# Hybrid attention and expert block: output projection in plain float32, and an earlier release of the weight ring

## The chip, the cores and the metric

One core of one Trainium2 chip runs the whole block in one launch. The metric is the device time of that core in microseconds. The kernel before was run three times: median 1216.62 us, from 1216.61 to 1217.84.

## What is computed

The input x has 256 rows of 1024 float32. The part of the reference that matters here:

```
h = rms_norm(x, attn_norm_g[l])
proj = jnp.einsum('bsd,de->bse', h, w_in[l])                 # 1024 x 6400
...                                                          # two attention branches ya, yb; gates g
mix = g[:, :, 0] * ya + g[:, :, 1] * yb
x = x + jnp.einsum('bsd,de->bse', mix, w_out[l])             # 1024 x 1024
x = x + moe_ffn(rms_norm(x, ffn_norm_g[l]), ...)             # router, top 4 of 32 experts
```

An expert has a gate-up matrix of 1024 x 2048 and a down matrix of 1024 x 1024; all 32 are applied, each to the rows that chose it.

## The kernel before, in words

All five engines run hand-written programs that wait for each other through counting semaphores. `P` is 128, `TT` = 2 row tiles (`t`), `KB` = 8 blocks of the inner dimension, `CH` = 512 columns in a dense chunk. There are `N_IN` = 13 chunks of the input weights and `N_OUT` = 2 of the output weights, numbered on as 13 and 14.

**The ring.** `ring` (line 153) has six buffers of 8 x 512 floats in each partition, 2,048 KB each. While the dense projections run, chunk c lies in buffer (c + 1) % 4 (`dense_buf`, line 99), and buffers 4 and 5 take turns as the place of the chunk's rounded part (`hi_buf`, line 104). Later all six, with two extra places made of four tensors that are free by then (line 178: `va`, a half of `gates`, `r_hq`, `tT`), hold chunks of expert weights. Gate-up and down chunks are also 2,048 KB.

**Split products.** ScalarE writes a rounded copy of each chunk (`split_hi`, line 558), VectorE the chunk less that copy over the chunk itself (`split_lo`, line 775). `float32_product` (line 1106) then adds three passes of eight matmuls: rounded times rounded, the rest of the activations (`tT_lo`) times rounded weights, rounded activations times the rest of the weights. The matmuls are of type float32r and 128 x 128 against 512.

**Slots.** The programs of TensorE, VectorE, ScalarE and GpSimd (POOL) go through 29 slots (line 501, 663, 891, 1181). A slot holds one projection unit (a chunk and a row tile, up to slot 25), and the stages of up to four attention items: scores, transposes of the probabilities one slot later (`item_t`), products with the values three slots later (`item_pv`), output four slots later. In even slots ScalarE rounds the next chunk (line 666): chunk 13 in slot 24, chunk 14 in slot 26. VectorE subtracts a chunk in halves (line 904), up to chunk 13.

**The output projection.** Behind the slots ScalarE applies the sigmoid to the gates (line 683), VectorE mixes the branches in four parts (lines 916 to 926), TensorE transposes each part (line 1201), and ScalarE copies it, rounded, from PSUM to `mixT_hi` (line 689), which lies in `r_hq`. VectorE writes the rest of it to `tT_lo` (line 928) and subtracts chunk 14 (line 934). TensorE makes `out_product(t, d)` for (0,0), (1,0), (0,1), transposes of two sums, then (1,1), the other transposes and the router (lines 1226 to 1237). VectorE adds each product to x (`x1_sum`, line 936), which SP has loaded again into `xres`. Then come the router's choice (VectorE, line 950), the gather of the rows for the first two experts and job 0.

**Jobs.** A job is a pair of experts: 12 chunks, of which two are used at once, one for each expert of the pair (64 columns of weights each, side by side in the array; line 1283). Its six slices are four of gate-up and two of down. Each ends with an increment of `slice_done`. There are 16 jobs; more, if an expert has more than 64 rows.

**SP's queue** issues all weight loads in one order, and each waits for the semaphore that frees its place. Behind the dense chunks it goes through the six buffers in the order of their last dense use (line 391), which before is 0, 1, 2, 5, 3, 4: buffer 0 when chunk 11 is done (`proj_mm`), then x again, buffer 1 when chunk 12 is done, the first extra chunk when the mix is made and its first transposes are done, buffers 2 and 5 when `out_mm` is 2, buffers 3 and 4 and the second extra chunk when it is 4. From chunk 8 of job 0 on (line 407) each pair of loads waits for `slice_done`.

## Time and profile before

| | us |
|---|---|
| median of three runs | 1216.62 |
| the profiled execution's own time | 1216.42 |
| its span, first to last instruction | 1214.6 |
| TensorE busy | 1101.3 |
| VectorE busy | 350.3 |
| ScalarE busy | 241.0 |
| GpSimd busy | 73.6 |

The mean granted clock of TensorE is 0.972 of full speed. 442.14 MB were moved, a mean of 364 GB/s. PE is the matmuls, PEld the weight loads beside them; a float32 matmul leaves two records of each, a float32r matmul one. Starts are given in us from the first instruction, and the release of a wait is inferred from the semaphores. A matmul's record goes on until its last result is out, so neighbouring records overlap, and the step between starts is the cost of one.

### The profile page before, as it was taken

What the parts mean: (1) busy time and instruction counts of PE and PEld (TensorE: products, weight loads), DVE (VectorE), ACT (ScalarE), POOL (GpSimd) and SP (SyncE); (2) the same over time, 40 slices, a digit from 0 to 9 for tenths busy, and PEclk for the clock granted to TensorE, in tenths of its full rate; (3) what the DMA queues carried; (4) which work ended last, traced back from release to release, by engine and by line L of the source; (5) the groups of instructions that cost most, each with busy time, mean ns of one, the idle gap of its engine ahead of it and who ended that gap; (6) DMA issues with size and microseconds to landing.
All of it is one profiled execution on the core that took longest, in us unless ns stands there. A gap on an engine that the chain in (4) does not pass through costs nothing.

```text
span 1214.6 us, 13759 instructions
## 1 busy us (share of the span) xinstructions
PE 1101.3 (91%) x5185; PEld 543.9 (45%) x5185; DVE 350.3 (29%) x785; ACT 241.0 (20%) x501; POOL 73.6 (6%) x129
## 2 busy tenths in 40 slices
PE   5989899789998898989899998999998989899988
PEld 4767778673443434343434343434343434343433
DVE  4586664642130303030312121212121212121212
ACT  4476576510100001010101010101010101010101
POOL 4423430000000000000000000000000000000000
PEclk9989999789999999999999999999999999999999
DMA  8554444487899999999999999999999999999994
GB/s 278 205 192 156 164 139 157 178 336 286 336 423 428 424 430 422 431 422 431 424 427 425 428 424 429 424 428 425 427 425 426 427 426 426 425 429 424 427 424 203
DMA packets 55249, 442.14 MB, mean 364 GB/s; under 512 B 4524, under 2 KB 5624, under 8 KB 22104
## 3 DMA queue, kind: packets, MB, share of 16 engines
q1 hardware_dynamic: 52896, 436.23, 86.8%
q0 software_dynamic: 1680, 5.39, 1.7%
q8 instruction: 16, 0.26, 0.1%
q10 hardware_dynamic: 648, 0.19, 0.1%
q14 instruction: 9, 0.07, 0.0%
HBM read 440.69 MB, written 1.10 MB: 364 GB/s over the span
## 4 chain that ended last, share of the span: by engine, by line
DMA 50%; PE 40%; DVE 3%; ACT 3%; issue 1%; SPq 1%; POOL 1%; POOLq 0%; ACTq 0%; DVEq 0%
DMA ring<-in_expert_w_gate_up 49%; PE bank L1288 24%; PE bank L1087 14%; PE bank L1092 1%; SPq L374 1%; DMA ring<-in_w_in 1%; ACT ring_r L566 1%; ACT e L633 1%; PE bank L1312 1%; DVE gates L911 0%; DVE ring_r L781 0%; POOL ss L505 0%; DVE e L849 0%; DVE e L868 0%; POOL rs L506 0%
## 5 line engine op out<-in xcount | busy, mean ns | idle before, releaser
L1288 PE MATMUL bank<-ring,r_k 128*64 128x512 f32 x3040 | 692.5, 608 | 74.5 <-DMA ring<-in_expert_w_gate_up 72.7
L1288 PEld LDWEIGHTS bank<-ring,r_k 128*64 128x64 f32 x3040 | 238.8, 140 | 496.2 <-issue 492.4
L1035 DVE TENSOR_TENSOR xres<-xres,bank 128x512 f32<-128x512 f32 x68 | 46.8, 688 | 527.1 <-PE bank L1087 527.1
L712 ACT ACTIVATE gates<-gates 128x256 f32<-128x256 f32 x64 | 26.4, 412 | 536.7 <-DVE gates L1041 536.7
L1087 PE MATMUL bank<-ring_r,xres_r 128*128 128x512 f32 (+1 forms) x416 | 106.5, 399 | 4.6 <-ACT ring_r L566 3.6
L1087 PEld LDWEIGHTS bank<-ring_r,xres_r 128*128 128x128 f32 x416 | 76.6, 195 | 20.7 <-issue 4.0
L1041 DVE TENSOR_SCALAR gates<-bank 128x256 f32<-128x256 f32 x64 | 27.2, 424 | 185.4 <-PE bank L1288 185.2
L1087 PE MATMUL bank<-pT,yb 128*128 128x128 f32 x544 | 68.9, 287 | 1.0 <-DVE pT L994 1.0
L781 DVE TENSOR_TENSOR ring_r<-ring,ring_r 128x2048 fp32r<-128x2048 f32 (+1 forms) x30 | 66.3, 2214 | 7.8 <-ACT ring_r L566 7.8
L1087 PEld LDWEIGHTS bank<-pT,yb 128*128 128x128 f32 x544 | 67.5, 202 | 1.0 <-DVE yb L963 1.0
L1087 PE MATMUL bank<-r_qb,pT 128*128 128x512 f32 x128 | 63.5, 618 | 1.2 <-DVE xres L1035 0.8
L734 ACT ACTIVATE r_qb<-bank 128x512 f32<-128x512 f32 x32 | 19.1, 597 | 204.0 <-PE bank L1288 204.0
L1087 PE MATMUL bank<-ring_r,tT_r 128*128 128x512 f32 (+1 forms) x240 | 58.9, 388 | 0.0
L566 ACT ACTIVATE ring_r<-ring 128x2048 fp32r<-128x2048 f32 (+1 forms) x30 | 53.9, 1847 | 2.0 <-DMA ring<-in_w_in 1.9
L1087 PEld LDWEIGHTS bank<-ring_r,tT_r 128*128 128x128 f32 x240 | 45.4, 193 | 9.7
L720 ACT ACTIVATE r_k<-bank 128x256 f32<-128x256 f32 x64 | 24.4, 382 | 99.2 <-PE bank L1312 99.2
L1087 PEld LDWEIGHTS bank<-r_qb,pT 128*128 128x128 f32 x128 | 21.7, 189 | 42.5 <-issue 40.9
L1312 PEld LDWEIGHTS bank<-ident,r_qb 128*128 128x128 f32 x128 | 20.2, 204 | 25.9 <-issue 25.1
L1069 DVE TENSOR_TENSOR r_k<-bank,g 128x512 f32<-128x512 f32 x32 | 22.1, 691 | 28.1 <-PE bank L1087 28.1
L633 ACT ACTIVATE e<-e,nmax 128x128 f32<-128x128 f32 x64 | 28.3, 447 | 6.0 <-DVE nmax L858 6.0
L1045 DVE SCALAR_TENSOR_TENSOR gates<-gates 128x256 f32<-128x256 f32 x64 | 27.2, 425 | 6.6
L1312 PE MATMUL bank<-ident,r_qb 128*128 128x128 f32 x128 | 28.9, 307 | 0.0
(180 smaller groups left out, 587.7 us busy)
## 6 DMA issues: line engine op xcount, KB each, us to landing
ring<-in_expert_w_gate_up SPq DMA_DIRECT2D x126, 2048.0 KB, 17.1
ring<-in_expert_w_down SPq DMA_DIRECT2D x64, 2048.0 KB, 17.2
ring<-in_w_in SPq DMA_DIRECT2D x12, 2048.0 KB, 10.0
bt<-bias_line POOLq DMA_DIRECT2D x16, 256.0 KB, 4.0
ring<-in_w_out SPq DMA_DIRECT2D x2, 2048.0 KB, 9.4
xres<-in_x SPq DMA_DIRECT2D x4, 512.0 KB, 3.9
ring<-in_w_in SPq DMA_DIRECT2D x1, 1024.0 KB, 5.1
va<-in_expert_w_gate_up SPq DMA_DIRECT2D x1, 1024.0 KB, 5.3
```

Of the source, the lines that this page charges most:

```text
L566: nc.scalar.activation(ring_r[:, hi_buf(c), kk, 0:w], ring[:, dense_buf(c), kk, 0:w], ACT.Copy).then_inc(w_hi_ready, 1)
L633: last = nc.scalar.activation(e[:, b, m, c0:c1], e[:, b, m, c0:c1], ACT.Exp, bias=nmax[:, b, m, t:t + 1], accum_out=dsum[:, b, m, t:t + 1])
L712: nc.scalar.activation(sigm[:, n % 2, :], gate_c[:, n % 2, :], ACT.Sigmoid, scale=ALPHA).then_inc(sigm_ready, 1)
L720: nc.scalar.activation(actT[:, 2 * n:2 * n + 2, :], Z[n % 2][:, 0:2 * P].rearrange("p (b s) -> p b s", b=2), ACT.Copy).then_inc(actT_ready, 1)
L781: nc.vector.tensor_tensor(ring_r[:, dense_buf(c), kk, 0:w], ring[:, dense_buf(c), kk, 0:w], ring_r[:, hi_buf(c), kk, 0:w].bitcast(F), ALU. ...
L1035: nc.vector.tensor_tensor(xs, xs, Z[t][:, :], ALU.add).then_inc(scat_read, 1)
L1041: nc.vector.tensor_scalar(gate_c[:, n % 2, :], src[:, 0], LIMIT, None, ALU.min).then_inc(gate_ready, 1)
L1045: nc.vector.scalar_tensor_tensor(prod[:, n % 2, :], up_c[:, n % 2, :], 1.0, gate_c[:, n % 2, :], ALU.add, ALU.mult).then_inc(prod_ready, 1)
L1069: nc.vector.tensor_tensor(xgT[:, 4 * b:4 * b + 4, :], XG[b][:, :].rearrange("p (b s) -> p b s", b=4), g2[:, 4 * b:4 * b + 4].unsqueeze(2). ...
L1087: return nc.tensor.matmul(ps, lhsT, rhs, start=start, stop=stop)
L1288: last = nc.tensor.matmul(ps[half, :], lhsT[:, k0 + r, half], chunk_row(m + a, r, c0, first), start=opens and r == 0, stop=closes and r == ...
L1312: last = nc.tensor.transpose(Z[n % 2][:, b * P:(b + 1) * P], act_sb[:, n % 2, b::2], ident[:, :])
```

## The change

- Output products no longer use the split: `out_product` multiplies `mixT`, now kept in plain float32, with the loaded chunk itself, in eight float32 matmuls.
- ScalarE's rounding of chunks 13 and 14, VectorE's subtractions of them and the rest of the mixed activations go, and with them the semaphore `mixT_lo_ready`. ScalarE's copy of the transposed mix stays (`mixT_ready`).
- Buffers 4 and 5 are last used for chunks 12 and 11, so SP's order becomes 0, 5, x again, 1, 4. Half of the second extra chunk (the place `tT`) is loaded ahead of the wait for the mix. Then come the first extra chunk, buffer 2 at `out_mm` 2, buffer 3 at 4, and the other half of the second extra chunk (the place `r_hq`).

```diff
--- before.py
+++ after.py
@@ -108,7 +108,7 @@
 
 def last_dense_use(buf):
 
-    return max(g for g in range(N_DENSE) if buf in (dense_buf(g), hi_buf(g)))
+    return max(g for g in range(N_DENSE) if buf == dense_buf(g) or g < N_IN and buf == hi_buf(g))
 
 
 def first_col(c):
@@ -156,7 +156,7 @@
         tT, tT_lo = sb_both("tT", [P, KB, SEQ])
 
         r_hq, r_hq_r = sb_both("r_hq", [P, TT * D])
-        mixT_hi = r_hq_r[:, :].rearrange("p (k s) -> p k s", k=KB)
+        mixT = r_hq[:, :].rearrange("p (k s) -> p k s", k=KB)
         h = r_hq[:, :].rearrange("p (t n) -> p t n", t=TT)
         qT_a = r_hq[:, :].rearrange("p (b s) -> p b s", b=KB)
         r_k = sb("r_k", [P, TT * D])
@@ -282,7 +282,7 @@
         consts, pool_chain, dve_chain = sem("consts"), sem("pool_chain"), sem("dve_chain")
         line_mm, line_sb = sem("line_mm"), sem("line_sb")
         lam_dots, lam_exps, gains_scaled = sem("lam_dots"), sem("lam_exps"), sem("gains_scaled")
-        mixT_hi_ready, gains_mm = sem("mixT_hi_ready"), sem("gains_mm")
+        mixT_ready, gains_mm = sem("mixT_ready"), sem("gains_mm")
         g1_in = sem("g1_in")
         xsq, xrs, h_ready, hT_mm, xT_lo_ready = (sem(n) for n in ("xsq", "xrs", "h_ready", "hT_mm", "xT_lo_ready"))
         proj_mm, proj_act, proj_dve = sem("proj_mm"), sem("proj_act"), sem("proj_dve")
@@ -291,8 +291,8 @@
             sem(n) for n in ("s_mm", "s_read", "nmax_ready", "exp_ready", "p_ready"))
         pT_mm, pT_ready, o_mm, o_ss, o_rs, o_read = (
             sem(n) for n in ("pT_mm", "pT_ready", "o_mm", "o_ss", "o_rs", "o_read"))
-        sig_g, mix_ready, mixT_mm, mixT_lo_ready, out_mm, x1_ready = (
-            sem(n) for n in ("sig_g", "mix_ready", "mixT_mm", "mixT_lo_ready", "out_mm", "x1_ready"))
+        sig_g, mix_ready, mixT_mm, out_mm, x1_ready = (
+            sem(n) for n in ("sig_g", "mix_ready", "mixT_mm", "out_mm", "x1_ready"))
         x1sq, x1rs, h2_ready, x1T_mm, x1T_ready = (
             sem(n) for n in ("x1sq", "x1rs", "h2_ready", "x1T_mm", "x1T_ready"))
         route_mm, logit_ready, wexp_ready, mask_ready, pos_mm, comb_ready, jobs_ready = (
@@ -382,28 +382,30 @@
                     w, k0, rows = w_dn, (m // 2 - GU_SLICES) * ROWS_DN, ROWS_DN
                 return w[0, bass.ds(ex, 1), k0 * P:(k0 + rows) * P, :].rearrange("a (k p r) n -> p (a k) (r n)", p=P, r=2)
 
-            def load_extra(n):
+            def load_extra(n, b):
                 src = job_chunk(0, RING + n)
-                for b in range(2):
-                    sp.dma_start(extra[n][b], src[:, 0, b * 2 * D:(b + 1) * 2 * D]).then_inc(extra_in[n], 16)
-
-
-            for m in sorted(range(RING), key=last_dense_use):
+                sp.dma_start(extra[n][b], src[:, 0, b * 2 * D:(b + 1) * 2 * D]).then_inc(extra_in[n], 16)
+
+
+            free_first = sorted(range(RING), key=last_dense_use)
+            for m in free_first:
                 if last_dense_use(m) < N_IN:
                     sp.wait_ge(proj_mm, TT * (last_dense_use(m) + 1))
                 else:
                     sp.wait_ge(out_mm, TT * (last_dense_use(m) - N_IN + 1))
                 load(m, job_chunk(0, m))
-                if m == 0:
+                if m == free_first[1]:
                     sp.wait_ge(proj_mm, N_UNITS)
                     for t in range(TT):
                         sp.dma_start(xres[:, t, :], x[0, t * P:(t + 1) * P, :]).then_inc(x_again[t], 16)
-                if m == 1:
+                if m == free_first[3]:
+                    load_extra(1, 1)
                     sp.wait_ge(mix_ready, 2 * TT)
                     sp.wait_ge(mixT_mm, 2)
-                    load_extra(0)
+                    for b in range(2):
+                        load_extra(0, b)
             sp.wait_ge(out_mm, TT * N_OUT)
-            load_extra(1)
+            load_extra(1, 0)
             for m in range(RING + EXTRA, JOB_CHUNKS):
                 sp.wait_ge(slice_done, SLICE_DONE[(m - EXTRA - RING) // 2])
                 load(m - EXTRA, job_chunk(0, m))
@@ -663,7 +665,7 @@
             for s in range(N_SLOTS):
                 if s < N_UNITS:
                     unit_out(s)
-                if s % TT == 0 and s // TT + 1 < N_DENSE:
+                if s % TT == 0 and s // TT + 1 < N_IN:
                     split_hi(s // TT + 1)
                 if is_normed(s - 1):
                     qk_out(s - 1)
@@ -689,9 +691,9 @@
             for t in range(TT):
                 for b in range(2):
                     act.wait_ge(mixT_mm, 2 * t + b + 1)
-                    nc.scalar.activation(mixT_hi[:, 4 * b:4 * b + 4, t * P:(t + 1) * P],
+                    nc.scalar.activation(mixT[:, 4 * b:4 * b + 4, t * P:(t + 1) * P],
                                          TR[t][b][:, :].rearrange("p (b s) -> p b s", b=4),
-                                         ACT.Copy).then_inc(mixT_hi_ready, 1)
+                                         ACT.Copy).then_inc(mixT_ready, 1)
             for d in range(N_OUT):
                 for t in range(TT):
                     act.wait_ge(x1_ready, TT * d + t + 1)
@@ -901,7 +903,7 @@
                     lambda_value()
                 if s in ITEM_AT:
                     item_scores(ITEM_AT[s])
-                if s // TT + 1 < N_DENSE - 1:
+                if s // TT + 1 < N_IN:
                     split_lo(s // TT + 1, (s % TT,))
                 if is_normed(s):
                     norm_scale(s)
@@ -924,14 +926,6 @@
                     nc.vector.tensor_tensor(ga, ga, va[:, t, c0:c1], ALU.mult)
                     link(nc.vector.tensor_tensor(gb, gb, yb[:, t, c0:c1], ALU.mult))
                     nc.vector.tensor_tensor(ga, ga, gb, ALU.add).then_inc(mix_ready, 1)
-
-            for t in range(TT):
-                for b in range(2):
-                    dve.wait_ge(mixT_hi_ready, 2 * t + b + 1)
-                    part = (slice(None), slice(4 * b, 4 * b + 4), slice(t * P, (t + 1) * P))
-                    nc.vector.tensor_tensor(tT_lo[part], TR[t][b][:, :].rearrange("p (b s) -> p b s", b=4),
-                                            mixT_hi[part].bitcast(F), ALU.subtract).then_inc(mixT_lo_ready, 1)
-            split_lo(N_DENSE - 1)
 
             def x1_sum(t, d):
 
@@ -1208,11 +1202,15 @@
             def out_product(t, d):
                 if d:
                     pe.wait_ge(x1_ready, t + 1)
-                float32_product(PROJ[t][:, :], mixT_hi, N_IN + d, t, CH, mixT_lo_ready).then_inc(out_mm, 1)
+                c = N_IN + d
+                pe.wait_ge(dense_in[c % DENSE_RING], 16 * (c // DENSE_RING + 1))
+                for kk in range(KB):
+                    last = mm(PROJ[t][:, :], mixT[:, kk, t * P:(t + 1) * P], ring[:, dense_buf(c), kk, :], kk == 0, kk == KB - 1)
+                last.then_inc(out_mm, 1)
 
             def x1_transpose(t, b):
                 pe.wait_ge(x1_ready, TT * b + t + 1)
-                pe.wait_ge(mixT_lo_ready, 2 * t + b + 1)
+                pe.wait_ge(mixT_ready, 2 * t + b + 1)
                 for kk in range(4 * b, 4 * b + 4):
                     last = nc.tensor.transpose(TR[t][b][:, (kk % 4) * P:(kk % 4 + 1) * P], xres[:, t, block_cols(kk)], ident[:, :])
                 last.then_inc(x1T_mm, 1)
@@ -1223,9 +1221,9 @@
                     last = mm(LG[t][:, 0:NE], x1T[:, kk, t * P:(t + 1) * P], rw[:, kk, :], kk == 0, kk == KB - 1)
                 last.then_inc(route_mm, 1)
 
-            pe.wait_ge(mixT_hi_ready, 2)
+            pe.wait_ge(mixT_ready, 2)
             out_product(0, 0)
-            pe.wait_ge(mixT_hi_ready, 4)
+            pe.wait_ge(mixT_ready, 4)
             out_product(1, 0)
             out_product(0, 1)
             x1_transpose(0, 0)
```

## Rows read from the trace of the kernel before

**Rows 1.** The page: the chain's shares by engine, and the rate in forty slices.
```profile
GB/s 278 205 192 156 164 139 157 178 336 286 336 423 428 424 430 422 431 422 431 424 427 425 428 424 429 424 428 425 427 425 426 427 426 426 425 429 424 427 424 203
...
DMA 50%; PE 40%; DVE 3%; ACT 3%; issue 1%; SPq 1%; POOL 1%; POOLq 0%; ACTq 0%; DVEq 0%
```

**Rows 2.** The chain in order of time, 266 to 334 us: start, length, what.
```profile
266.06 6.01 PE bank L1087 x32
...
274.06 7.02 PE bank L1288 x32
...
306.82 3.77 PE bank L1087 x32
...
326.13 7.04 PE bank L1288 x32
...
333.84 17.39 DMA ring<-in_expert_w_gate_up
```

**Rows 3.** Windows of 272 to 306 us; last columns: granted clock, DMA share, GB/s.
```profile
272.00:274.00 2.00, 1.23 (x9) 0.33 (x6) 0.69 (x1) 1.66 (x2) 0.00 (x0) 1.00 0.91 385
...
274.00:281.00 7.00, 7.00 (x33) 2.21 (x32) 0.00 (x0) 0.00 (x0) 0.00 (x0) 1.00 0.02 8
...
304.00:306.00 2.00, 2.00 (x12) 0.81 (x10) 1.73 (x5) 0.69 (x2) 0.00 (x0) 1.00 0.01 4
```

**Rows 4.** Timeline of SP's queue, 203 to 259 us: start, length, issue.
```profile
203.61 0.35 SPq L374 DMA_DIRECT2D ring<-in_expert_w_gate_up  x1
...
216.20 0.43 SPq L374 DMA_DIRECT2D ring<-in_expert_w_gate_up  x1
...
245.43 12.70 SPq L374 DMA_DIRECT2D ring<-in_expert_w_gate_up  x4
...
258.65 0.67 SPq L388 DMA_DIRECT2D tT<-in_expert_w_gate_up  x1
```

**Rows 5.** Timeline of TensorE in the output projection.
```profile
232.35 3.76 PE L1087 MATMUL bank<-ring_r,r_hq_r 128*128 128x512 f32 x8
...
247.05 1.98 PE L1087 MATMUL bank<-ring_r,tT_r 128*128 128x512 f32 x8
...
250.69 1.11 PE L1217 MATMUL bank<-ident,xres 128*128 128x128 f32 x8
...
251.55 2.09 PE L1087 MATMUL bank<-ring_r,r_hq_r 128*128 128x512 f32 x8
...
257.13 0.63 PE L1217 MATMUL bank<-ident,xres 128*128 128x128 f32 x4
```

**Rows 6.** Windows of 222 to 238 us, with TensorE's granted clock.
```profile
222.00:224.00 2.00, 1.59 (x12) 1.40 (x10) 0.74 (x2) 2.00 (x2) 0.00 (x0) 0.68 0.97 418
...
234.00:236.00 2.00, 2.00 (x6) 1.52 (x6) 2.00 (x2) 0.00 (x0) 0.00 (x0) 0.50 0.93 389
236.00:238.00 2.00, 2.00 (x10) 1.59 (x9) 2.00 (x2) 0.00 (x0) 0.00 (x0) 0.91 1.03 430
```

**Rows 7.** The chain: down projection of job 0, and one scatter between two slices.
```profile
281.08 1.91 PE bank L1087 x4
...
311.28 13.88 PE bank L1288 x64
```

**Rows 8.** The chain in slots 24 and 25.
```profile
209.87 2.58 ACT ring_r L566 x2
...
216.81 0.87 PE bank L1092 x6
```

**Rows 9.** Timeline of the last projection, the rounding, transposes and subtractions.
```profile
214.19 1.12 PE L1087 MATMUL bank<-ring_r,xres_r 128*128 128x256 f32 x8
...
224.87 3.70 ACT L566 ACTIVATE ring_r<-ring 128x2048 fp32r<-128x2048 f32 x2
...
231.58 1.12 PE L1092 MATMUL bank<-ident,gates 128*128 128x128 f32 x4 [0.75 <-DVE gates L926]
...
233.97 4.48 DVE L781 TENSOR_TENSOR ring_r<-ring,ring_r 128x2048 fp32r<-128x2048 f32 x2
```

## The prediction

> **What bounds the kernel now.** I read the page's chain and transfer rates first [rows 1]. Transfers of the expert weights and TensorE make up nearly the whole chain, and from the twelfth of the forty slices on the rate stands at 422 to 431 GB/s. At 425 GB/s a chunk of 2,048 KB (2.097 MB) takes 4.93 us. From there the end is set by bytes, so no product and no split in that stretch matters. What matters is when the stretch begins, and who holds it back.
>
> The chain in order of time [rows 2] answers that: from 266.06 us to the chunk that is waited for at 333.84 us it is made of TensorE's gather, the first expert products (job 0 starts at 274.06) and what follows them. The windows [rows 3] say the same from the other side. The DMA engines are at 0.91 up to 274, then at 0.02 from 274 to 281 and at 0.01 from 304 to 306, although most of the weights are still to be fetched. They are full of buffers, not short of time: eight chunks lie in the ring and the two extra places, and the next load waits for job 0's first slice. The queue of SP [rows 4] shows it too: chunk 0 is issued at 203.61, chunk 1 at 216.20, the four others of the ring from 245.43, the last half of an extra chunk at 258.65. The next issue comes when `slice_done` first rises, near 281. So everything behind 274 hangs on the start of job 0, with the same distance before and after, and the forecast is the shift of that start.
>
> **The change, part by part.**
>
> **1. The four products (in: plain; out: three passes).** A product of before is 24 matmuls. In the third of them, sixteen matmuls lie between 247.05 (where the rest's eight start) and the transposes at 250.69 [rows 5]: 3.64 / 16 = 0.2275 us each, 24 x 0.2275 = 5.46 us. All four run from 232.35 to 257.13, which is 24.78 us. Transposes take 0.86 of it (250.69 to 251.55), which leaves 23.92. Of that 4 x 5.46 = 21.84 is work at full clock and 2.1 is the lower clock: the granted clock is 0.50 (1.2 GHz) from 234 to 236 and 0.91 as a mean of 236 to 238 [rows 6], so it rises at 236.4, that is 4.0 us after the first product began, in which half of the work of 4.0 us was lost.
>
> A plain product is 8 matmuls of float32, 128 rows and 128 columns of weights against 512. The nearest row with many in succession is the down projection [rows 7], 64 records in 13.88 us. There each float32 matmul leaves two records, and two matmuls of 64 columns stand side by side in the array; a pair of records therefore takes 2 x 13.88 / 64 = 0.434 us, and a matmul of the full width, with its two records one behind the other, 0.868. Eight are 6.94 us. The other end comes from full-width float32 itself: two matmuls (4 records) with the changes of tile around them take 1.91 us, 0.955 each, 7.64 a product. Below, I allow 6.86: the last record of such a row outlasts its step by 0.16 us (1.98 for eight steps of 0.2275 in rows 5), and (13.88 - 0.16) / 64 gives 0.429 a step. I take 6.94, since eight and more of the same shape follow one another as in the long row.
>
> New: 4 x 6.94 + 2.0 for the clock = 29.8 us against 23.9, so **+5.9 us** on TensorE. That all of it lies on the path follows from rows 2 and 5: the products run without a gap, and the routing waits for the last. The two ends give +5.5 (6.86) and +8.7 (7.64).
>
> The Trainium skill, "FP8 and Floating Point Precision", section TensorE Precision Notes, says that true float32 goes through the array in four passes; "TensorE: Matmul & The Clock Gate", section Back-to-back issue gap, has 518 cycles for 512 columns. By these, taking every pass alike, four passes instead of three cost 32 x 0.216 = 6.9 us more (an estimate from that page), which speaks against the change more strongly than the rows do, because this trace's rounded passes are slower (0.2275) than that.
>
> **2. The splits that go.** ScalarE rounds two chunks less, VectorE subtracts two less and makes no rest of the mixed activations (four operations, and two of 128x2048).
> - First chunk's rounding: the chain has it at 209.87, 2.58 us [rows 8], ahead of the copy of transposed probabilities and the exponentials of the last attention item. Its transposes start at 216.81. Without it they could start at 216.81 - 2.58 = 214.2. But TensorE's last input projection ends at 214.19 + 1.12 = 215.3 [rows 9], and the transposes are behind it. So the transposes move by 216.81 - 215.3 = **-1.5 us**; the next lateness is TensorE's own. Behind them the attention output, ScalarE's copy, the sigmoid and VectorE's mixing follow in the chain at unchanged lengths. VectorE's half subtractions were in the shadow of those.
> - Second chunk's rounding, 224.87 to 228.57 [rows 9]: it delays copies of the mix, but TensorE doesn't start a product before its own last transposes at 231.58, which wait for VectorE's mixing. Covered: 0. If that cover were gone it would cost up to 1.5 us.
> - VectorE's two subtractions from 233.97 [rows 9] lie beside the first product; its first sum is due at its end. 0.
> Bounds of this part: 0 (if something else holds the last item) to -3.7, a whole rounding (the twin in rows 9).
>
> **3. The loads.** Chunks 4 and 5 and half of an extra chunk are issued with the last projections, two further waits go, and one half chunk (the place of the mix) stays behind the last product. That is 2.5 chunks or 2.5 x 4.93 = 12.3 us of transfer moved from behind 245 to between 204 and 232, where rows 4 show SP idle. Since rows 3 show the DMA engines idle from 274 anyway, I cost it at **0**. What remains behind the products is chunk 3 and half a chunk, 1.5 x 4.93 = 7.4 us, issued near 261.5 and landed near 269, while job 0 then begins near 278.5. On SP the load of x is now behind two chunks instead of one: 9.9 us from 203.6 is 213.5, and x was asked for only after 215.3; nothing is added. No wait is added on SP: those on the mix and the transposes stand behind the new issues. POOL's queue is unchanged.
>
> **4. Everything behind the products** (routing, gather, job 0) keeps its code: 0, save for the clock.
>
> Sum: +5.9 - 1.5 = **+4.4 us**. Against the profiled execution (span 1214.6, own time 1216.42) that is a span of 1219.0 and 1220.8; against the median 1216.62, **1221.0 us**. A measurement of this kernel can tell about 0.2% (2.4 us) from no change.
>
> **The rivals.**
> - **A: the clock favours the new order (0 to +3 us).** The clock had fallen in 222 to 224 while TensorE was busy 1.59 of 2 us [rows 6]. With the last item 1.5 us nearer to the projections it may rise earlier or not fall. That saves up to 2.0 on the first product: +2.4. The gather behind the routing took 6.01 us at the lower clock against 3.77 later [rows 2], another 2.2: +0.2, or 1216.8 us. For it: these shifts are of the size of the effect. Against: the idle stretch while VectorE mixes is as long as before. 0.14.
> - **B: dearer (+6 to +9).** Products at 7.64 (+7.2 in all), or the lost 1.5 not won back (+5.9), or the first product wholly at 1.2 GHz (2 x 6.94, 4.9 more than the 2.0 counted: +9.3 at most). 1224 us. 0.13.
> - **C: faster, through the transfers.** If job 0 or the first slices wait for weights, then what counts is the bytes still to be moved when the products end, and 12.3 us of them are gone: 4.4 - 12.3 = -7.9, 1208.7 us. Its place would be the wait of the first expert product for chunks, at 274; for it speaks that the transfers end at just that moment [rows 3]. It decides if the last chunk lands later than its slice begins, which is not 274 but 274.06 + 3 x 7.02 + 2 x 1.91 = 298.9 (three slices and two products between them, rows 2 and 7), some 25 us after the landing. Against it also the chain from 266 to 333, in which no transfer stands [rows 2]. 0.06.
> - **D: the edit moves nothing**, because products are hidden behind the transfers anyway: 1216.6. It would need a transfer in the chain before 333. 0.03.
>
> **How the numbers follow.** The forecast (+3 to +6) has 0.64. The likeliest time is 1221.0. The range leaves out C, D and the ends of A and B: 1218.1 (A's middle) to 1223.8 (7.64 per product). Slower by over 0.2% (above 1219.05): 0.64 + 0.13 + a third of A = 0.82. Within: the rest of A and D, 0.12. Faster: C, 0.06.
>
> **What would show it.** Right: between two neighbouring out products 6.9 us, not 5.5; the first about 8.9; the last input item's transposes at 215.4; last product ending near 261.5; job 0 starting near 278.5; the idle stretch of the DMA engines ahead of the first reload still there, and longer (from about 271); the first wait for a transfer near 338. Wrong: if the first expert slices wait for a transfer (C), if a product takes under 6 us or over 7.5, if the granted clock stays at 1.00 from 222 to 236 (A), or if job 0 starts before 274 although the products end later.

## The result, and the profile after

The changed kernel's median is 1223.58 us (four runs, 1221.92 to 1224.24), the ratio to the kernel before 1.0066 with a 95% interval of 1.0049 to 1.0083. A second comparison on another occasion gave 1.0058 (1.0045 to 1.0072). It is slower, by 6.0 to 10.1 us by the first interval and 5.5 to 8.8 by the second. The forecast was 4.4, with 3 to 6 around it: the medians lie 7.0 us apart, and 1.0066 means 8.0 us or 1224.6, beyond the upper end of the stated range (1223.8), which the median 1223.58 just keeps. The profiled execution took 1223.12 us with a span of 1221.4, 6.8 more than before.

The page of the changed kernel, rate and chain, beside [rows 1]:

```profile
GB/s 278 195 197 161 159 138 186 319 172 216 323 426 425 426 429 424 428 423 429 423 430 423 430 424 429 424 428 424 429 424 427 425 426 426 426 427 425 428 424 202
...
DMA 49%; PE 41%; DVE 3%; ACT 3%; issue 2%; SPq 1%; POOL 1%; DVEq 0%; ACTq 0%; POOLq 0%
```

The steady stretch is the same, 423 to 430 GB/s. What is new is ahead of it: 319 GB/s in the eighth slice, where 178 stood, and 172 and 216 in the ninth and tenth, where 336 and 286 stood. The transfers were moved forward as the change says.

Its chain in order of time, beside [rows 2, 7, 8]:

```profile
217.31 0.88 PE bank L1086 x6
...
233.19 21.98 PE bank L1081 x48
...
256.12 6.88 PE bank L1081 x16
...
264.51 2.53 PE bank L1081 x21
...
273.06 5.69 PE bank L1081 x32
...
280.75 7.02 PE bank L1286 x32
```

Job 0 begins at 280.75, where it began at 274.06: 6.69 us later, and 6.8 is what the span has grown (1.4 of it lies ahead of mark a of the table below). From there to the last instruction it is 940.7 us here and 940.6 before. So the end did shift with the start of job 0, and the whole question is what happened ahead of it.

SP's queue of the changed kernel, beside [rows 4]:

```profile
204.97 0.82 SPq L374 DMA_DIRECT2D ring<-in_expert_w_gate_up  x2
...
217.75 0.90 SPq L374 DMA_DIRECT2D ring<-in_expert_w_gate_up  x2
218.70 0.49 SPq L387 DMA_DIRECT2D tT<-in_expert_w_gate_up  x1
...
248.34 15.01 SPq L374 DMA_DIRECT2D ring<-in_expert_w_gate_up  x2
263.39 0.43 SPq L387 DMA_DIRECT2D r_hq<-in_expert_w_gate_up  x1
287.81 9.81 SPq L374 DMA_DIRECT2D ring<-in_expert_w_down  x4
```

Two chunks leave at 205, two more and a half at 218, and only one chunk and a half wait behind the last product. The next loads still wait for the first slice, at 287.8. Windows (the last three columns are granted clock, DMA share, GB/s), beside [rows 3, 6]:

```profile
222.00:224.00 2.00, 1.80 (x9) 1.83 (x9) 0.30 (x2) 2.00 (x2) 0.00 (x0) 0.55 0.88 352
...
234.00:236.00 2.00, 2.00 (x4) 0.84 (x3) 0.00 (x0) 0.00 (x0) 0.00 (x0) 0.54 1.00 397
...
266.00:268.00 2.00, 2.00 (x15) 2.00 (x14) 0.77 (x5) 0.32 (x1) 0.00 (x0) 0.64 0.96 410
272.00:274.00 2.00, 1.04 (x8) 0.97 (x5) 1.86 (x11) 0.00 (x0) 0.00 (x0) 0.50 0.17 70
276.00:278.00 2.00, 2.00 (x16) 2.00 (x16) 0.69 (x1) 0.00 (x0) 0.00 (x0) 0.80 0.00 0
280.00:282.00 2.00, 2.00 (x10) 0.62 (x10) 0.00 (x0) 0.67 (x1) 0.00 (x0) 1.00 0.00 0
```

But for some small transfers the DMA engines are idle from 272.3 on, 8.4 us ahead of job 0 and 15.5 ahead of the next issue. Before the change they went idle about when job 0 began, 7 us ahead of the next issue [rows 3]. The clock fell to 1.2 GHz in 222 to 224 as before, and rose at 235.8; it fell again at 266.6, now in the middle of the router's matmuls, and came back only at 276.8, after 10.2 us. In the kernel before it was low from 263.7 to 270.5, 6.8 us:

```profile
262.00:264.00 2.00, 0.44 (x4) 0.32 (x3) 1.33 (x7) 0.32 (x1) 0.00 (x0) 0.92 0.99 426
...
270.00:272.00 2.00, 2.00 (x18) 1.98 (x16) 0.61 (x1) 0.00 (x0) 0.00 (x0) 0.88 1.03 422
```

### The profile page after: what moved, and what is told of

It reads as the page before. It is cut to its first block, busy times and chain, and to the rows that moved or that the text cites. A ratio compares the mean times of both kernels' runs of the same rounds, so it can differ in the third digit from the quotient of the medians.

```text
span 1221.4 us, 13681 instructions
## 1 busy us (share of the span) xinstructions
PE 1106.7 (91%) x5153; PEld 539.4 (44%) x5153; DVE 339.1 (28%) x777; ACT 234.2 (19%) x497; POOL 73.2 (6%) x129
## 4 chain that ended last, share of the span: by engine, by line
DMA 49%; PE 41%; DVE 3%; ACT 3%; issue 2%; SPq 1%; POOL 1%; DVEq 0%; ACTq 0%; POOLq 0%
DMA ring<-in_expert_w_gate_up 48%; PE bank L1286 25%; PE bank L1081 14%; DMA ring<-in_w_in 1%; PE bank L1086 1%; SPq L374 1%; ACT e L635 1%; ACT ring_r L568 1%; PE bank L1310 1%; DVE gates L913 0%; DVE ring_r L783 0%; POOL ss L507 0%; DVE e L870 0%; DVE e L851 0%; POOL rs L508 0%
## 5 line engine op out<-in xcount | busy, mean ns | idle before, releaser
L783 DVE TENSOR_TENSOR ring_r<-ring,ring_r 128x2048 fp32r<-128x2048 f32 (+1 forms) x26 | 57.2, 2204 | 8.2 <-ACT ring_r L568 8.2
L1081 PE MATMUL bank<-ring_r,tT_r 128*128 128x512 f32 (+1 forms) x208 | 51.1, 389 | 0.0
L568 ACT ACTIVATE ring_r<-ring 128x2048 fp32r<-128x2048 f32 (+1 forms) x26 | 46.5, 1839 | 3.3 <-DMA ring<-in_w_in 3.3
L1081 PEld LDWEIGHTS bank<-ring_r,tT_r 128*128 128x128 f32 x208 | 39.4, 194 | 8.3
L1081 PE MATMUL bank<-ring,r_hq 128*128 128x512 f32 x64 | 29.2, 616 | 0.0
## 6 DMA issues: line engine op xcount, KB each, us to landing
tT<-in_expert_w_gate_up SPq DMA_DIRECT2D x1, 1024.0 KB, 16.6
```

The costliest lines, as they stand in the source:

```text
L568: nc.scalar.activation(ring_r[:, hi_buf(c), kk, 0:w], ring[:, dense_buf(c), kk, 0:w], ACT.Copy).then_inc(w_hi_ready, 1)
L783: nc.vector.tensor_tensor(ring_r[:, dense_buf(c), kk, 0:w], ring[:, dense_buf(c), kk, 0:w], ring_r[:, hi_buf(c), kk, 0:w].bitcast(F), ALU. ...
L1081: return nc.tensor.matmul(ps, lhsT, rhs, start=start, stop=stop)
```

## The table that the experiments are read by

Five marks can be read in every timeline: ScalarE's copy of the last gate columns of slot 24 (a), the last attention item's transposes (b), the first output product (c), VectorE's last output sum (d), the first expert product (e). The last column is from e to the last instruction. All in us, worked out from starts in the timelines.

```
kernel                a       a-b    b-c    c-d    d-e    a-e    rest
before             209.51   7.30  15.54  24.98  16.66  64.48  940.6
before_again       210.56   7.31  15.54  24.95  16.66  64.46  940.6
before_third       209.35   7.31  15.54  24.98  16.64  64.47  941.0
changed            210.87   6.44  15.68  30.04  17.65  69.81  940.7
after_again        209.64   6.44  15.69  31.00  17.59  70.72  940.6
after_third        209.03   6.44  15.68  30.08  17.64  69.84  940.5
only_products      208.38   7.31  15.68  30.56  17.63  71.18  941.1
old_load_order     208.15   6.44  15.68  30.01  17.66  69.79  940.9
first_pass_only    209.02   7.30  15.54  10.83  17.65  51.32  939.8
half_round_late    207.99   6.44  15.54  25.42  17.67  65.07  940.6
warm_before        209.08   7.30  15.19  23.10  15.66  61.25  940.8
warm_after         209.91   6.44  15.27  28.62  16.83  67.16  940.6
split_fill_late*   208.39   6.44  15.18  23.08  16.80  61.50  941.6
padded_26          211.21   7.30  b-d 46.26    17.63  71.19   940.8
padded_16          206.87   7.31  b-d 44.09    16.58  67.98   941.3
padded_32          211.18   7.31  b-d 47.51    16.58  71.40   940.9
```

(* split_fill_late_half.) The routing below is the stretch d-e. In the padded kernels fillers stand ahead of the first product, so b to d is given in one (40.52 in the kernel before). The columns agree within some hundredths wherever the code is the same, except the ones in which the clock plays. Mark a does not: it lies between 206.87 and 211.21, whatever the kernel. In part that follows the landing of the first weights (ScalarE's first rounding starts between 12.85 and 16.23 us), and from there to mark a it is another 193.1 to 195.3 us. Between profiles of one kernel this is most of the difference; for the runs without a profile that is not shown.

## The experiments

**The same kernel again, and one part at a time.** after_again is the changed kernel.

> The changed kernel once more, for its spread and a second profile. Theory P (the four products cost 5.1 us more by their own rows, one rounding less gives 0.9 back, the rest of the 6.8 us between the two profiles is where the first load landed and when the clock fell): the products again 6.86 us apart; the start of the last input projection and the length of the router's stretch differ from the first profile by about 1 us either way; time 4 to 7 us above the kernel before. Rival L (the moved loads disturb something, which makes the missing 2.6 us): the same distances upstream and in the router as in the first profile, to 0.2 us.

Ratio 1.0058. The products' sums are 6.77, 6.87 and 7.82 us apart, as in the first profile. Mark a lies 1.2 us earlier than there and within 0.3 of the kernel before: that part of the first difference was no effect of the change. But the routing (d-e) is 17.59 again. For the routing theory P's "either way" was wrong. The products' stretch is 0.96 us longer than in the first profile, because the clock rose 4.8 us behind the first product's start and not 2.9.

only_products:

```diff
-                float32_product(PROJ[t][:, :], mixT_hi, N_IN + d, t, CH, mixT_lo_ready).then_inc(out_mm, 1)
+                c = N_IN + d
+                pe.wait_ge(w_lo_ready, 2 * c + 2)
+                for kk in range(KB):
+                    last = mm(PROJ[t][:, :], mixT[:, kk, t * P:(t + 1) * P], ring[:, dense_buf(c), kk, :], kk == 0, kk == KB - 1)
+                last.then_inc(out_mm, 1)
...
-                    nc.vector.tensor_tensor(ring_r[:, dense_buf(c), kk, 0:w], ring[:, dense_buf(c), kk, 0:w],
+                    nc.vector.tensor_tensor(ring_r[:, dense_buf(c) if c < N_IN else hi_buf(c), kk, 0:w], ring[:, dense_buf(c), kk, 0:w],
```

> The kernel before with only its four output products made plain. The roundings and subtractions for chunks 13 and 14 and for the mix are still made but not used (the subtraction goes to the place of the rounded part), and the loads keep the order of before. Theory P: job 0 starts 5.1 to 5.9 us later than before, counted from the last input projection, the last item's transposes stay where they were; time 1216.6 + 5.5 = 1222. Rival L: the same 5.1 on the products, but less in total than the changed kernel, by 1.5 us or more.

Ratio 1.0048 (1.0035 to 1.0061), 5.8 us. The products alone make the kernel slower by about as much as the whole change does (1.0058, 1.0045 to 1.0072). Their stretch takes 30.56 us against 24.98, and the routing is again longer by 1.0. The timeline of the last projections in only_products, beside [rows 8, 9]:

```profile
208.64 3.71 ACT L566 ACTIVATE ring_r<-ring 128x2048 fp32r<-128x2048 f32 x2
...
212.24 0.86 ACT L643 ACTIVATE pT<-bank 128x384 f32<-128x384 f32 x2
...
215.69 0.88 PE L1092 MATMUL bank<-ident,e 128*128 128x128 f32 x6 [1.50 <-DVE rden L873]
```

With the rounding in place the copy of the probabilities waits until 212.24, and the transposes come 7.31 us behind mark a, as in the kernel before. Without it they come at 6.44. So the dropped rounding is worth 0.87 us, which the intervals of the times can't tell apart.

old_load_order:

```diff
-    return max(g for g in range(N_DENSE) if buf == dense_buf(g) or g < N_IN and buf == hi_buf(g))
+    return max(g for g in range(N_DENSE) if buf in (dense_buf(g), hi_buf(g)))
...
-                if m == free_first[3]:
-                    load_extra(1, 1)
+                if m == free_first[1]:
...
-            load_extra(1, 0)
+            for b in range(2):
+                load_extra(1, b)
```

> The changed kernel with the load order of before: chunks 2, 5, 3, 4 and the whole second extra chunk wait for the output products again. Theory P: the moved loads are worth nothing, so the time equals the changed kernel's within 1 us, and job 0 doesn't wait for a chunk. If the moved loads gave something: slower by up to 12.3 us. Rival L: faster than the changed kernel by 1.5 to 3 us.

Ratio 1.0051 (1.0039 to 1.0064) against 1.0058 (1.0045 to 1.0072): no difference that can be told. The intervals are too wide to exclude rival L's 1.5 us, but the rows do: in the table each distance is the changed kernel's, a-e 69.79 against 69.81. The earlier release of the ring moves neither job 0 nor what is behind it. Rival L falls by the rows.

first_pass_only:

```diff
-                float32_product(PROJ[t][:, :], mixT_hi, N_IN + d, t, CH, mixT_lo_ready).then_inc(out_mm, 1)
+                c = N_IN + d
+                pe.wait_ge(w_hi_ready, 2 * c + 2)
+                pe.wait_ge(w_lo_ready, 2 * N_IN + 2)
+                for kk in range(KB):
+                    last = mm(PROJ[t][:, :], mixT_hi[:, kk, t * P:(t + 1) * P], ring_r[:, hi_buf(c), kk, :], kk == 0, kk == KB - 1)
+                last.then_inc(out_mm, 1)
...
-            split_lo(N_DENSE - 1)
```

> The kernel before with the first of the three passes alone in the output products: the parts of the result that come from the rests of weights and activations are left out, as is the subtraction of chunk 14. 16 of 24 matmuls a product go. Theory P (everything behind the products is a fixed distance from them): the four products take 4 x 1.82 us and up to 2 more for the clock, 14 to 15 us less than before, and the end moves by the same 14 to 15 us: 1202. Rival T (transfers take over once the products are short): the last chunks, asked for behind the products, hold the first job back, and the end moves by less than 12 us.

Ratio 0.9882 (0.9868 to 0.9896), 14.4 us faster. The timeline of the fourth sum and of the first expert product, and two windows (the last columns are clock, DMA share, GB/s):

```profile
242.69 0.68 DVE L938 TENSOR_TENSOR xres<-xres,bank 128x512 f32<-128x512 f32 x1
...
260.34 1.94 PE L1291 MATMUL bank<-ring,r_k 128*64 128x512 f32 x8
```

```profile
263.00:264.00 1.00, 1.00 (x8) 0.40 (x6) 0.00 (x0) 0.00 (x0) 0.00 (x0) 1.00 0.95 385
264.00:265.00 1.00, 1.00 (x6) 0.29 (x4) 0.00 (x0) 0.00 (x0) 0.00 (x0) 1.00 0.15 49
```

The products' stretch shrinks from 24.98 to 10.83, that is by 14.15, and the routing again takes 17.65 us, although the loads that wait for products (five chunks, issued from 237.7 on) now end only near 264, some 4 us after job 0 has begun. No transfer took over, and theory T falls. From a to e it is 13.2 us less: 14.15 less in the products, 1.0 more in the routing. From e to the end it is 0.8 us less than before (939.8). So time on this path comes back at the end within 1 us, in both directions.

**What the clock costs, and why the routing is longer.**

> The kernel before once more, for a second profile. Up to here its single profile has 16.66 us from the last output sum to the first expert product, and all five others have 17.6. Theory K (the granted clock falls at another moment of that stretch from run to run, and the first profile was a lucky one): 17.6 here too, and then none of the 1 us belongs to the change. Rival S (the longer products themselves make the clock fall earlier): 16.7 again.

16.66 us again, so the 1.0 us in the routing belongs to the change; before_third and after_third repeat it.

> A third profile of the kernel before, for the stretch from the last output sum to job 0 (16.66 us twice; 17.6 in all kernels with longer products and in the one with a late half rounding). Theory S (something in the kernel before keeps the clock up longer there): 16.7 again. Theory K (it falls at another moment from run to run): may be 17.6.

> A third profile of the changed kernel, for the same stretch. Theory S: 17.6 again. Theory K: sooner or later a value between 16.6 and 17.6.

16.64 and 17.64. In three profiles of the kernel before the clock falls 6.3 us behind the last sum, when the router is over; in three of the changed one after 3.5, 4.5 and 3.6, while it runs. The next three kernels keep the split products and only lengthen them, with fillers:

```diff
             def out_product(t, d):
                 if d:
                     pe.wait_ge(x1_ready, t + 1)
+                for _ in range((7, 7, 6, 6)[2 * d + t]):
+                    mm(O[:, :], ones[0:96, :], b3[:, 0:CH])
```

(4 and 8 ahead of each in the other two.)

> Split products of before, lengthened by 26 fillers, 7 or 6 ahead of each. If the plain products make the routing longer by their length alone: 17.6 us from the last sum to job 0, the clock falling 3.4 to 4.6 us after the sum, and a time like that of the kernel with only the products changed (1.0048, 1.0035 to 1.0061). If by their kind: 16.65, and about 1 us less in time.

> The same with 16 fillers, 3.4 us. If any change of length moves the fall of the clock: 17.6. If the kernel before is no special case of length: 16.65.

> The same with 32 fillers, 8 ahead of each product, 6.9 us in all. If any change of length moves the fall of the clock: 17.6 us from the last sum to job 0. If the kernel before is no special case of length: 16.65.

With 26 the ratio is 1.0064 (1.0050 to 1.0078) and d-e is 17.63; with 16 and with 32, one execution each (1217.86 and 1225.30 us), d-e is 16.58. By the rows padded_26 and only_products are equally long (a-e 71.19 and 71.18), yet their ratios are 1.0064 and 1.0048: two comparisons can differ by 2 us where the rows show nothing. Router and gather on TensorE in padded_26, whose last sum begins at 264.77:

```profile
266.12 4.64 PE L1087 MATMUL bank<-rw,r_k 128*128 128x32 f32 x32
...
274.37 6.09 PE L1087 MATMUL bank<-pT,yb 128*128 128x128 f32 x32 [0.96 <-DVE pT L994]
```

The window of padded_26 in which the clock falls:

```profile
268.00:270.00 2.00, 2.00 (x15) 2.00 (x14) 0.77 (x5) 0.32 (x1) 0.00 (x0) 0.69 1.01 434
```

The same of padded_16, whose last sum begins at 258.27:

```profile
259.62 3.76 PE L1087 MATMUL bank<-rw,r_k 128*128 128x32 f32 x32
...
267.00 5.92 PE L1087 MATMUL bank<-pT,yb 128*128 128x128 f32 x32 [0.96 <-DVE pT L994]
```

And the window of padded_16 in which it falls:

```profile
264.00:266.00 2.00, 0.26 (x5) 0.21 (x5) 1.90 (x7) 0.32 (x1) 0.00 (x0) 0.61 1.01 426
```

The clock falls at 268.8, 4.0 us behind the sum and inside the router, or at 264.4, 6.2 behind it and after the router. In the first case the router's 32 records take 4.64 us in place of 3.76, and the gather 0.2 more. It is the length of what stands ahead that decides, not the kind of product, and not simply "longer": by b-d, 3.6 and 7.0 us more leave 16.6, 5.7 more and 14.2 less give 17.6, and so does the kernel with the late half rounding, in which the transposes come 0.9 earlier.

The early fall is only half of it. In every kernel with 17.6 the clock stays low for 10.2 us of this stretch, in every one with 16.6 for 6.8 us, and where in the stretch the loss falls doesn't matter: in the first profile of the changed kernel the router took 5.07 us and the gather 0.3 less than before, in after_again (fall at 4.5) the router took 4.19 and the gather 0.5 more. Both have 17.6. What fixes the moments at which the clock changes relative to the code stays open.

warm_before and warm_after fill TensorE's idle time with bf16 matmuls:

```diff
+            def keep_busy(ps, n):
+                for _ in range(n):
+                    mm(ps[:, :], ones[0:96, :], b3[:, 0:CH])
...
                 for b in range(2):
+                    keep_busy(PROJ[1], (8, 7, 5, 4)[2 * t + b])
                     pe.wait_ge(mix_ready, 2 * t + b + 1)
```

(and 2 ahead of each of the last two value products, 9 and 3 ahead of the routing's waits for the mask and for h2.)

> The kernel before with idle time of TensorE filled by bf16 matmuls whose result nobody reads: 2 ahead of each of the last two value products, 8, 7, 5 and 4 ahead of the four waits for a part of the mix, 9 and 3 in the routing. Theory K: the granted clock stays at 1.00 through the mix and the routing, the first output product takes 5.5 us, not 7.5, the stretch from the last sum to job 0 is 14.4 us, not 16.7 to 17.6; in all 4 to 5 us faster, 1212.5. Rival: the filling delays the transposes of the mix and the routing by as much as the clock gives; no gain.

> The changed kernel with the same filling. Theory K: 4 to 6 us faster than the changed kernel, that is about 1218.5, and still 5 us slower than the kernel before with the filling, since the products' own price stays: 6.86 against 5.46, four times, less 0.9.

In warm_before 4 to 5 us were expected and a time of 1212.5. The median is 1213.91 against 1215.30, and the ratio 0.9991 (0.9979 to 1.0003) is not told from no change: that forecast missed. The rows did more of what was expected, if not all (16.7 to 14.4 us in the routing was expected, 15.66 came). TensorE in warm_before:

```profile
231.57 2.09 PE L1087 MATMUL bank<-ring_r,r_hq_r 128*128 128x512 f32 x8
233.51 1.98 PE L1087 MATMUL bank<-ring_r,tT_r 128*128 128x512 f32 x8
...
256.01 3.76 PE L1087 MATMUL bank<-rw,r_k 128*128 128x32 f32 x32
...
264.39 4.01 PE L1087 MATMUL bank<-pT,yb 128*128 128x128 f32 x32 [0.21 <-DVE pT L994]
...
270.33 7.09 PE L1301 MATMUL bank<-ring,r_k 128*64 128x512 f32 x32
```

The first product's passes run at full pace from the start (1.94 us to the next, where the step was 3.56), and the gather takes 4.01 us in place of 6.01. From a to e it is 61.25 us, 3.2 less than before. warm_after has 67.16, 2.7 to 3.6 less than the changed kernel. The times: 0.9991 for warm_before, where the 3.2 us of the rows would give 0.9974, just outside its interval, and 1.0022 (1.0011 to 1.0033) for warm_after, which is 4.4 us below the changed kernel's 1.0058 of another occasion. In the first the rows promise more than the time gives, in the second less; why is not shown. The clock still fell for a while in the routing of both, in spite of the fillers. By the rows 5.9 us lie between the two kernels, 4.7 of them in the stretch from a to d: that is the change at full clock, four products at 1.4 less 0.9.

**What held the last attention item.** half_round_late moves half of chunk 13's rounding behind the sigmoid, with its subtraction:

```diff
-                    split_hi(s // TT + 1)
+                    split_hi(s // TT + 1, (0,) if s // TT + 1 == N_IN else (0, 1))
...
                         nc.scalar.activation(gates[:, t, :], gates[:, t, :], ACT.Sigmoid).then_inc(sig_g, 1)
+                    split_hi(N_IN, (1,))
...
-                if s // TT + 1 < N_DENSE - 1:
+                if s // TT + 1 < N_DENSE - 1 and s != N_UNITS - 1:
...
+            split_lo(N_IN, (1,))
             split_lo(N_DENSE - 1)
```

> The kernel before with the second half of chunk 13's rounding moved behind the sigmoid on ScalarE, and its subtraction behind the mix on VectorE. Nothing is left out. If the whole rounding in slot 24 is what held the last item by 0.86 us (7.30 against 6.44 from ScalarE's copy of the last gates to the item's transposes), half of it (1.85 us) ends before the value products are done and costs nothing: 6.44 here too, and 0.9 us faster than before, which the rows show more surely than the time. Rival: the late half holds up the third pass of the first product, and the gain is given back.

The timeline:

```profile
208.25 1.90 ACT L566 ACTIVATE ring_r<-ring 128x2048 fp32r<-128x2048 f32 x1
...
210.97 0.87 ACT L643 ACTIVATE pT<-bank 128x384 f32<-128x384 f32 x2 [0.82 <-PE bank L1089]
...
214.43 0.87 PE L1094 MATMUL bank<-ident,e 128*128 128x128 f32 x6 [0.63 <-DVE rden L874]
```

Half of the rounding costs nothing, as expected: the copy of the probabilities waited 0.82 us for TensorE even so, and the transposes come at 6.44. But the time is 0.9999 (0.9989 to 1.0008). The table shows the gain of 0.87 more than spent again: 0.44 in the first product, where the clock rose 4.9 us behind its start and not 4.0, and 1.0 in the routing.

value_product_early puts TensorE's value product of slot 24 ahead of its projection:

```diff
             for s in range(N_SLOTS):
+                if s == N_UNITS - 2:
+                    item_pv(ITEM_AT[s - PV_LAG])
                 if s < N_UNITS:
                     project(s)
...
-                if s - PV_LAG in ITEM_AT:
+                if s - PV_LAG in ITEM_AT and s != N_UNITS - 2:
```

> The changed kernel with TensorE's value product of slot 24 moved ahead of that slot's projection, so that ScalarE's copy of the last-but-one probabilities no longer waits for it. In the changed kernel the copy waits 2.62 us for TensorE, and the last item's transposes start 0.63 us after TensorE was free. If that wait is what cut the gain of the dropped rounding from 1.5 to 0.9 us, the 0.63 us of idle time ahead of the transposes go, and from the start of slot 24's work on TensorE to these transposes it is 0.6 us less. Rival (ScalarE is the bound by its own work, gates copy and exponentials): the gap stays. The time moves by less than can be measured.

The timeline of value_product_early:

```profile
214.53 0.87 ACT L645 ACTIVATE pT<-bank 128x384 f32<-128x384 f32 x2 [1.28 <-PE bank L1086]
...
218.06 0.88 PE L1086 MATMUL bank<-ident,e 128*128 128x128 f32 x6 [0.71 <-DVE rden L875]
```

The same instructions in the changed kernel:

```profile
213.85 0.87 ACT L645 ACTIVATE pT<-bank 128x384 f32<-128x384 f32 x2 [2.62 <-PE bank L1081]
...
217.31 0.88 PE L1086 MATMUL bank<-ident,e 128*128 128x128 f32 x6 [0.63 <-DVE rden L875]
```

The copy's wait shrinks from 2.62 to 1.28 us and is now for the transposes ahead of it, but the idle 0.6 to 0.7 us of TensorE stay (the rival). From ScalarE's copy to the transposes it is 3.5 us in both. The copy can't begin before the previous transposes, and the copy with the exponentials is longer than the projection that TensorE makes meanwhile. Besides, the value product met a wait of its own there (1.16 us for VectorE), so nothing was won. The one execution of this kernel took 1225.72 us. The 0.6 us that the expectation named did not go.

**The version that beats both.** split_fill_late_half joins half_round_late and the filling, with the split products.

> The kernel before with the late half rounding and the filling together, split products kept. From ScalarE's copy of the last gates to the first expert product: 64.5 in the kernel before, less 0.9 for the rounding, less 2.0 to 2.2 for the first product, less 1.0 in the routing: 60.4. The time 3 to 4 us below the kernel before, 0.997, if the parts add up; if the late half now holds up the first product, which is quicker at full clock, 1 us of it is lost.

Ratio 0.9955 (0.9939 to 0.9971), median 1209.8 us. 60.4 us from a to e were expected and 61.50 came, since the routing still had a stretch of low clock (16.80). This explains 3.0 of the 5.5 us; behind mark e this profile lost 1.0 (941.6). It was the slowest of its six runs (1213.28, the others 1209.1 to 1210.7), and what made the others faster is not shown. The late half did not hold up the products: they take 23.08 us, with 23.10 in warm_before. So the gain over the kernel before is measured, but only about half of it is explained.

## Why the prediction was right or wrong

The direction, the path and the largest term held; the sum was too small. Two of its terms failed: the rounding in slot 24 gave back 0.87 us and not 1.5 (step 2), and the routing, put at 0, cost 1.0 (step 4). The result lies where rival B was (+6 to +9), but not for B's reasons: a product took 6.86 us and not 7.64, and the first product ran at 1.2 GHz for 2.9 to 4.8 us and not throughout. Of the 1.5 us that B named as not won back, 0.6 were not.

- **What bounds the end.** Held. The distance from job 0 to the end is 940.5 to 941.0 us in all the profiles of both kernels. Some signs came late: in the first profile job 0 starts at 280.75 and not near 278.5, the last item's transposes at 217.31 and not at 215.4; 1.4 us of each lie ahead of mark a. And the chain meets its first transfer at 366 us, not at 338; the distance shows that this changed nothing.
- **Step 1, +5.9 for the products.** Held within 0.8 us. The size of a product was 6.86 us (6.76 and 6.87 between sums), the low one of the ends, 0.429 a record (the working of that end leaves out a factor: it is 2 x 13.72 / 64, for the pairs that stand side by side). The clock's share is no constant: the first product ran at 1.2 GHz for 2.9, 4.8 and 2.9 us in the three profiles of the changed kernel, where 4.0 were counted, and so the four cost 5.1, 6.0 and 5.1. The estimate of 6.9 us from the Trainium skill ("FP8 and Floating Point Precision" with "TensorE: Matmul & The Clock Gate", sections TensorE Precision Notes and Back-to-back issue gap) is above these. Its float32 matmul, four passes of 0.216 us, agrees with the 0.857 measured; the rounded passes of this trace took 0.2275 each, and that is most of the difference.
- **Step 2, -1.5 for the rounding.** This step failed in its size: 0.87 came back. The prediction took TensorE's last input projection, which ends at 215.3, for the next lateness; that was the wrong one, as TensorE stands idle for another 0.63 us behind it in the changed kernel. The copy of the probabilities waits for a value product (its buffer), 2.62 us in the changed kernel, and from there ScalarE's copy and exponentials take 3.5 us, longer than the projection. I had subtracted the rounding's share of the chain without following what the freed engine waits for next.
- **Step 3, the loads at 0.** Held, by the rows of old_load_order. Rival C is refuted by it and by first_pass_only.
- **Step 4, "0, save for the clock".** This failed: +1.0 us in the routing in every profile of the changed kernel. The prediction had the clock of the routing on the gaining side alone (rival A); on the dearer side (rival B) it had the clock only in the first product. It went the other way: the clock fell inside the router and stayed low for 10.2 us in place of 6.8. padded_26 shows the same with the split products kept.

With the measured terms, 5.1 to 6.0 for the products, 0.1 between b and c, less 0.9, and 1.0, it is 5.3 to 6.3 us, where I had 4.4. The profiled executions agree: 1223.12, 1222.81 and 1221.12 us against 1216.42, 1217.46 and 1216.54, 5.5 on average. The first profile pair's 6.8 has 1.4 more upstream of mark a. The medians say 7.0 us and the ratios 1.0066 and 1.0058; 5.3 to 6.3 us is 0.44 to 0.52%, at the low end of the second interval (0.45 to 0.72%), and only its upper end reaches the first (0.49 to 0.83%). What is left, 0.7 to 2.7 us, is seen in no profile and stays open; only_products and padded_26 differ by 2 us in time, too, without differing in the rows. The range, too, was made from steps of one trace and left no room for the spread of single runs (1211.95 to 1218.77 us for the kernel before, over all comparisons).

## What to carry to other kernels

A plain float32 matmul of full width cost 0.857 us for 512 columns and three rounded passes 0.683 (3 x 0.2275). Where VectorE's and ScalarE's splitting is hidden, the split was the cheaper way on TensorE; count what the change removes only where the chain goes through it, and then follow what the freed engine waits for next. Loads moved forward are worth something only if the buffers, not the consumers, come too late: an idle stretch of the DMA engines between the last load and the consumer says that they don't (here 8.4 us, and old_load_order, without the earlier loads, started job 0 at the same distance). A stage with a clock that may fall is not a constant when something ahead of it shifts; price it in both directions.

## What I had not expected of the hardware

- The clock fell while the records show TensorE busy without a gap, in the router's 32-column matmuls: at 266.6 us in the changed kernel, after the router had run for 2.2 us and with 2.00 of 2 us busy in that window.
- The moment of the fall stands nearly still relative to the code of one kernel: 6.34, 6.34 and 6.31 us behind the last sum in three profiles of the kernel before, although mark a differs by 1.2 us among them. In three of the changed kernel it is 3.53, 4.49 and 3.57, two values. An equal stretch of code was 1.0 us longer or not by shifts of 0.9 us upstream.
- Fillers of TensorE in the mix kept the clock at 1.00 there, and delayed no transpose: b-c even fell from 15.54 to 15.19.
